# Attention: both heads' turns ahead of the weighing, turned copies ahead of the masks and exponentials

## What was changed

The order of three queues changes, with no other edit. On TensorE both heads' turns of step s - 1 come before the weighing of step s - 2. On VectorE the copy of a head's turned low blocks comes before the next step's mask of the same head, and the reciprocal comes before the second mask. On ScalarE the copy of a head's turned high blocks comes before the next step's exponential of the same head.

```diff
--- before.py
+++ after.py
@@ -873,10 +873,9 @@
                     scores(s)
                 if 1 <= s <= NS:
                     turn(s - 1, 0)
+                    turn(s - 1, 1)
                 if s >= 2:
                     weigh(s - 2)
-                if 1 <= s <= NS:
-                    turn(s - 1, 1)
 
         @block.vector
         def _(dve):
@@ -912,15 +911,15 @@
                 nc.vector.tensor_tensor(K.B2[:, p, t * P:(t + 1) * P], ov[s % 2][:, 0, :], spread[s % 2][:, :], ALU.mult).then_inc(out_ok, 1)
 
             for s in range(NS + 2):
+                if 1 <= s <= NS:
+                    keep_low(s - 1, 0)
                 if s < NS:
                     mask(s, 0)
                 if 1 <= s <= NS:
-                    keep_low(s - 1, 0)
+                    keep_low(s - 1, 1)
+                    invert(s - 1)
                 if s < NS:
                     mask(s, 1)
-                if 1 <= s <= NS:
-                    invert(s - 1)
-                    keep_low(s - 1, 1)
                 if s >= 2:
                     finish(s - 2)
 
@@ -951,14 +950,14 @@
                 nc.scalar.activation(spread[s % 2][:, :], ov[s % 2][:, 1, :], ACT.Copy).then_inc(spread_ok, 1)
 
             for s in range(NS + 2):
+                if 1 <= s <= NS:
+                    keep_high(s - 1, 0)
                 if s < NS:
                     exps(s, 0)
                 if 1 <= s <= NS:
-                    keep_high(s - 1, 0)
+                    keep_high(s - 1, 1)
                 if s < NS:
                     exps(s, 1)
-                if 1 <= s <= NS:
-                    keep_high(s - 1, 1)
                 if s >= 2:
                     keep_spread(s - 2)
```

## The program it belongs to

```python
def one_block(args):
    qb, start = args
    s = jnp.einsum('bqhd,bkhd->bhqk', qb, k).astype(jnp.float32) * scale
    q_pos = start + jnp.arange(Q_BLOCK)
    s = jnp.where(k_pos[None, :] <= q_pos[:, None], s, -jnp.inf)
    p = jax.nn.softmax(s, axis=-1).astype(v.dtype)
    return jnp.einsum('bhqk,bkhd->bqhd', p, v)
```

## Baseline

| | before |
|---|---|
| time, median of 3 runs | 2758.93 us (2758.61 to 2761.28) |
| the profiled execution, from first to last instruction | 2759.4 us |
| TensorE, mean granted clock of the run | 0.974 |
| the attention stage | about 244 to 514 us |
| in 244 to 514 us: busy TensorE | 266.89 us |
| busy VectorE | 183.25 us |
| busy ScalarE | 141.78 us |

### One profiled run, no edit

How to read it: one execution, slowest core, us unless ns; L and a number is a source line. 1 busy time by engine, 2 the same in 40 slices (tenths; PEclk the granted TensorE clock), 3 DMA queues, 4 the chain that set the end, 5 groups by cost and what they waited for, 6 DMA issues and landing times. The chain is left out here.

```text
span 2759.4 us, 40781 instructions
## 1 busy us (share of the span) xinstructions
PE 2617.3 (95%) x13749; PEld 2114.1 (77%) x13749; DVE 1959.2 (71%) x2390; ACT 1704.3 (62%) x2288; POOL 544.1 (20%) x464
## 2 busy tenths in 40 slices
PE   8999999898999999998899997999998999999993
PEld 7886667676888888877678886777885888888882
DVE  6335766527888888875688864875335888888896
ACT  4235554424888888875466644883112888888883
POOL 0000000001344443330000000441000344434440
PEclk9999999998999999999999998999999999999996
DMA  4215110016999999977223346893114999999996
GB/s 173 84 46 183 40 47 24 32 62 246 378 378 382 385 387 386 383 274 270 67 92 119 114 150 226 310 341 138 46 39 162 359 393 381 371 381 379 381 371 241
DMA packets 243002, 636.03 MB, mean 230 GB/s; under 512 B 32488, under 2 KB 77056, under 8 KB 242752
## 3 DMA queue, kind: packets, MB, share of 16 engines
q1 hardware_dynamic: 211600, 575.66, 57.2%
q0 software_dynamic: 19136, 33.61, 3.2%
q10 hardware_dynamic: 12144, 25.17, 2.5%
HBM read 575.47 MB, written 94.52 MB: 243 GB/s over the span
## 5 line engine op out<-in xcount | busy, mean ns | idle before, releaser
L3015 DVE TENSOR_TENSOR moe_w_low<-moes_raw,moe_w_high 128x2048 fp32r<-128x2048 f32 x384 | 864.8, 2286 | 129.1 <-ACT moe_w_high L2944 129.0
L2944 ACT ACTIVATE moe_w_high<-moes_raw 128x2048 fp32r<-128x2048 f32 x384 | 721.4, 1914 | 52.9 <-PEq L155 39.3
L2806 POOL COPY moe_pick<-moes_tokens 128x1 int32 (+1 forms) x64 | 101.9, 1593 | 585.9 <-PE moe_px L2857 580.9
L174 PE MATMUL moe_py<-moe_w_high,moe_h_high 128*128 128x512 f32 x512 | 209.2, 409 | 0.0
L174 PE MATMUL moe_pg<-moe_w_high,moe_x_high 128*128 128x512 f32 x512 | 204.6, 400 | 0.0
L174 PE MATMUL moe_pu<-moe_w_high,moe_x_high 128*128 128x512 f32 x512 | 204.3, 399 | 0.0
L176 PE MATMUL moe_py<-moe_w_high,moe_h_low 128*128 128x512 f32 x512 | 201.1, 393 | 0.0
L176 PE MATMUL moe_pg<-moe_w_high,moe_x_low 128*128 128x512 f32 x512 | 200.9, 392 | 0.0
L176 PE MATMUL moe_pu<-moe_w_high,moe_x_low 128*128 128x512 f32 x512 | 200.9, 392 | 0.0
L175 PE MATMUL moe_py<-moe_w_low,moe_h_high 128*128 128x512 f32 x512 | 199.7, 390 | 0.0
L175 PE MATMUL moe_pu<-moe_w_low,moe_x_high 128*128 128x512 f32 x512 | 199.0, 389 | 0.0
(11 more groups left out here) (542 smaller groups left out, 6339.4 us busy)
## 6 DMA issues: line engine op xcount, KB each, us to landing
moes_raw<-in_w_gate SPq DMA_DIRECT2D x128, 1024.0 KB, 7.2
moes_raw<-in_w_up SPq DMA_DIRECT2D x128, 1024.0 KB, 7.4
moes_raw<-in_w_down SPq DMA_DIRECT2D x128, 1024.0 KB, 7.9
XC<-X SPq DMA_DIRECT2D x28, 512.0 KB, 3.1
Z<-sproj_z SPq DMA_DIRECT2D x32, 256.0 KB, 2.7
X<-in_w_in_ssd SPq DMA_DIRECT2D x16, 512.0 KB, 5.3
scan_z<-Z SPq DMA_DIRECT2D x32, 256.0 KB, 6.4
YS<-scan_y ACTq DMA_DIRECT2D x32, 256.0 KB, 6.7
```

What stands on the lines that cost most here:

```text
L174: nc.tensor.matmul(out, lh, rh, start=start, stop=False)
L2806: nc.gpsimd.tensor_copy(pick[a][:, :], M.tokens[:, bass.ds(b, 1)]).then_inc(picked[a], 1)
L2944: nc.scalar.activation(wh[c % SPLIT_SLOTS][:, :], M.raw[j][:, :], ACT.Copy).then_inc(w_high, 1)
L3015: nc.vector.tensor_tensor(wl[j][:, :], M.raw[c % RAW_SLOTS][:, :], bits(wh[j][:, :]), ALU.subtract).then_inc(w_low, 1)
```

## Timing with the edit

Slower: a run takes 1.7% more time than it did.

The change makes the kernel slower: 2808.36 us, the median of four runs (2804.46 to 2814.88), against 2760.11 us for the kernel before on the same chip. The ratio is 1.0173, 95% interval 1.016 to 1.0185. The profiled execution spans 2806.2 us, 46.8 us more than the one before.

What follows compares the result with a forecast made beforehand. It took the attention stage's loop of handovers, not any engine's work, as the bound: 37.8 us of copies and 10.3 us of reciprocals, 48 us together, with perhaps 5 us back, about +43 us, hence 2802 us, range 2772 to 2830 us.

Steps and rivals of the forecast that it cites:

- loop of handovers: Attention stage, 244 to 514 us: no engine much short of work, TensorE waits between its turns, VectorE's queue a serial chain.
- one copy and one reciprocal more per step, 48 us: Attention loop over 64 steps: half of the copies' 75.5 us, 37.8 us, and 10.3 us of reciprocals, no longer hidden.
- the other handover: VectorE, attention steps: first mask also waits for head 0's turn, behind all scores, through the first copy; no size given.
- VectorE's chain in the three-tile step before: From one first mask to the next, 375.04 to 377.95 us: 2.91 us, said to contain one turned copy, 0.42 us.
- The buffers' wait, 0.8 us per long step, not added: TensorE idle while head 1's turn needs buffers head 0's copies free; about half the steps, mostly inside the same loop.
- Little loss in the first two tiles, 5 us back: First two tiles of each pair, with the longest tiles' weighings, stay TensorE's and lose little: perhaps 5 us back.
- The way to a faster kernel: Weighing behind both turns covers masks and exponentials, removing waits ahead of the finish, 29 us: 2730 us; chance of faster 0.07.

## Afterwards

### Why the prediction was right, and where it was not

The kernel was forecast to lose 42 us (2802 us, range 2772 to 2830 us) and loses 48 us (2808.36 against 2760.11 us, ratio 1.0173). The direction and the place were right: the attention stage's loop of handovers got longer, with no engine doing more.

**Main cause.** VectorE's queue now puts the copy of a head's turned tile ahead of the next step's mask of that head. The copy waits for the turns, the turns stand behind the scores of both heads, and the next scores wait for the mask; so mask, scores, turn and copy, which before partly ran side by side, form one chain. A three-tile step of the latent heads went from 2.90 to 3.45 us, one of the dilated heads from 2.59 to 3.59 us. The steps of rows of two to five tiles (the short steps) lose 26.7 of the stage's 45.0 us; with VectorE's order put back and the rest of the change kept they lose 2.8 us, and the kernel takes 2784.86 us, 0.78% above before and not 1.73%. The orders of the copies on VectorE and ScalarE without the new place of the turns lose 36.5 us there, and 2.05% in all.

**The second part.** In the longer steps and the one-tile steps (together the long steps) the change loses 18.3 us. There either order alone already costs as much: the turns' order alone 25.5 us, the copies' orders alone 22.6 us, so the two overlap and don't add up. One known share is the turn buffers, two for both heads: head 1's turns wait until head 0's are copied out. With a third buffer 8.1 us of the 18.3 us came back. The other 10.2 us stayed with a third buffer (the dilated steps of six and seven tiles hardly moved) and were not isolated further.

**The term that was mis-sized: one copy and one reciprocal more per step, 48 us.** The forecast took the second copy and the reciprocal, ahead of the second mask, for the length that the loop gains. With both put behind that mask again, only 0.47% came back, about 13 us. In the dilated pairs, whose scores wait for both masks, the term is there: three-tile steps got 0.39 us shorter, of 0.57 us that the copy and the reciprocal take. In the latent pairs the steps of two and three tiles got next to nothing back (0.02 us), since the second copy runs beside the scores there. The forecast did name the other handover, that a first mask can no longer begin on its scores alone but waits for head 0's turn, and gave it no price. In the short steps it is the larger one: with the first copy behind the first mask again they got 16.5 us shorter, against 7.2 us for the second copy and the reciprocal. Over the whole stage it is not, 7.5 us against 12.4 us: with the first copy behind its mask the long steps got 9.0 us longer, 5.8 us of it in the latent eight-tile steps, where the second mask then starts 4.33 us after the first, behind both copies and the turns that they wait for. The parts don't simply add: a latent three-tile step takes 3.45 us with the change, 3.43 us with the second copy behind its mask, 3.30 us with the first, and 2.90 us with VectorE's whole order put back. VectorE's whole order put back gave 21.1 us of the stage's 45.0 us, less than half of the 48 us forecast for it; 23.9 us stayed with the turns' and ScalarE's orders, for which the sum had nothing. So the direction and the place were foreseen; that the sum came so near is luck.

The forecast also read VectorE's chain in the three-tile step before as holding one copy. The trace shows the second in the same step, ahead of the finish, where it filled time in which VectorE would have waited for the spread:

```profile
376.86 0.43 DVE L900 COPY att_pT<-att_tp 128x256 f32<-128x256 f32 x1
```

**The buffers' wait, 0.8 us per long step, not added.** The size is near what was measured, 24.3 us over 32 waits, but the rows that it was taken from don't give it: a copy begun 0.69 us after the first turn and 0.69 us long ends 0.29 us after eight turns of 1.09 us. On an eight-tile row 0.84 us were measured, because the copy began 1.11 us after the first turn, behind the finish. Leaving the wait out was right only in part. In the change as a whole a third buffer made the kernel about 8 us faster (ratios 1.0173 and 1.0143, whose intervals overlap), so most of the wait does lie beside other waits, as the forecast held. With VectorE's order as before, the turns still wait 24.3 us for copies and the stage loses 23.9 us; that the one makes the other is likely and not shown, as that kernel was not run with a third buffer.

**Little loss in the first two tiles, 5 us back.** This was wrong. The one- and two-tile steps lose about 8 us together; the two-tile steps of the latent heads went from 3.00 to 4.06 us. The rows that gave something back are others: the latent eight-tile steps, 6.05 to 5.30 us.

**The way to a faster kernel: the weighing covers the masks and exponentials and removes the waits ahead of the finish.** It does not. These waits rose from 27.1 to 80.7 us. Most of the rise comes with the turns' order: over the whole stage they are 29.8 us before, 82.3 us with the change, 72.1 us with the turns' order alone and 68.1 us with VectorE's order put back. In the change's trace the finish near 280 us waited 1.47 us for a copy on ScalarE that stands behind the second exponential; why this costs more with the new turns' order was not isolated.

### What to carry to other kernels

In a pipeline over several engines with queues in order, write down for each instruction that is moved what it waits for, and walk the loop once round with the new order: an instruction put ahead of another hands it its own wait as well as its own length. Here, in the short steps, the wait of the first copy (for turns behind all scores) cost 16.5 us and the second copy with the reciprocal 7.2 us, so price the handovers too, and check the loop step length by step length: the steps of two to five tiles and the others had different limits here.

### What the runs showed of the hardware

The granted clock did not fall in these stretches though TensorE was given more idle time. The stretches of the stage after the change, and the first of them before it (window; length, then busy us of TensorE, of its weight loads, of VectorE, ScalarE and GpSimd with counts; granted clock, DMA share, GB/s):

```profile
314.00:384.00 70.00, 55.74 (x551) 38.92 (x550) 41.17 (x121) 33.85 (x89) 0.00 (x0) 1.00 0.12 36
384.00:454.00 70.00, 64.29 (x543) 45.13 (x542) 39.67 (x118) 33.20 (x86) 0.00 (x0) 1.00 0.18 46
```

```profile
314.00:384.00 70.00, 69.27 (x645) 47.66 (x646) 50.69 (x142) 39.13 (x106) 0.00 (x0) 1.00 0.17 47
```

In the first of them TensorE was busy for 55.74 of 70 us, where the same window had 69.27 us busy before, and the clock stayed at 1.00 of full speed, its upper level of 2.4 GHz. So none of the loss in these windows is clock.
